# Four of the sixteen context gate tiles of block 3 moved ahead, into the two norms behind the first attention

## The diff under test

Two pairs of context gate tiles (those of heads 0 and 1, called CX0 to CX3) are computed where the two `stay_busy` calls stood, and leave the first group of `context_order`. For that the context gets a norm of its own in the last six steps of the attention: ACT squares it in steps 58 and 59, DVE sums the squares in steps 59 and 60 (three and four additions, each with a drain), PE averages in step 61, ACT takes the inverse root there, DVE multiplies in steps 62 and 63 (four and four), and ACT makes the high parts behind the attention (16 activations); DVE makes the eight low parts (`context_low`) in the layer norm, ahead of feature block 6. The later norm of the context stays, since the other 12 gate tiles and the values use it. POOL splits CX0 behind O4, CX1 behind O5, CX2 behind O6 and CX3 behind O7; their high parts have buffers of their own, so that these splits wait for their load alone. The tiles' places in the load order are behind O8, so the loads of all later tiles move back by four. The finished gates go to DRAM and come back in block 3. There the order of tiles, the places of the key turns, and ACT's order in the chain change: `values(0)` stands ahead of `decays(5)`, the key turn of head 7 behind the last value tile. The diff, without the renaming of semaphores:

```diff
-    first = [("c", i) for i in range(6)]
-    rest = [("v", 0)] + [("c", i) for i in (6, 7, 8)] + [("v", 1)] + [("c", i) for i in (9, 10, 11)]
-    rest += [("v", 2), ("c", 12), ("c", 13), ("v", 3), ("c", 14), ("c", 15)] + [("v", i) for i in range(4, 8)]
+    first = [("c", i) for i in range(CTX_AHEAD, 10)]
+    rest = [("v", 0), ("c", 10), ("c", 11), ("v", 1), ("v", 2), ("c", 12), ("c", 13), ("v", 3), ("c", 14), ("c", 15)]
+    rest += [("v", i) for i in range(4, 8)]
     return first, rest
 
 
 def context_bank(hd):
-    return hd if hd < 2 else 7
+    return {2: 0, 3: 1}.get(hd, 7)
...
-                load_tiles(sp, w0 + RING, n_w)
+                load_tiles(sp, w0 + RING, n_w + n_ahead)
 
             @block.gpsimd
             def _(pool):
-                halve_tiles(pool, w0, n_w)
+                for t in split_first or range(w0, w0 + n_w):
+                    halve_tiles(pool, t, 1)
...
-                    halve_tiles(pool, w0 + n_w, 2)
+                    halve_tiles(pool, w0 + n_w + n_ahead, 2)
...
-                stay_busy(pe, 6, 5 if square_next is None else 4)
+                if fill is None:
+                    stay_busy(pe, 6, 5)
+                else:
+                    fill(pe)
...
+            for i in range(CTX_AHEAD):
+                own_hi[CX0 + i] = as_r(32 + 2 * i, 2)
+            for t in (*range(O0, O0 + 5), CX0, O0 + 5, CX0 + 1, O0 + 6, CX0 + 2, O0 + 7, CX0 + 3, O0 + 8,
+                      CX0 + CTX_AHEAD, CX0 + CTX_AHEAD + 1):
+                split_next(t)
...
-                load_tiles(sp, t, O0 + EARLY + RING - t)
+                load_tiles(sp, t, O0 + RING - t)
+                sp.dma_start(cx_h, d["ctx_t"].rearrange("(k p) n -> p k n", p=P)).then_inc(cx_got, 16)
+                load_tiles(sp, O0 + RING, EARLY)
...
-                halve_tiles(pool, O0, EARLY)
+                halve_tiles(pool, O0, EARLY - 1)
+                halve_tiles(pool, CX0, 1)
+                halve_tiles(pool, O0 + EARLY - 1, 1)
+                halve_tiles(pool, CX0 + 1, 1)
...
+                    if n == NU - 3:
+                        pe.wait_ge(cx_summed_scaled_low, CX_SUMMED)
+                        nc.tensor.matmul(psum[:, 2, CTX:], mean_d, cx_total, start=True, stop=True).then_inc(cx_mean, 1)
...
+                    if n in (NU - 5, NU - 4):
+                        for k in range(1, 4) if n == NU - 5 else range(4, KT):
+                            dve.wait_ge(cx_squared_rooted_high, k + 1)
+                            nc.vector.tensor_tensor(cx_total, cx_sq[:, 0] if k == 1 else cx_total, cx_sq[:, k],
+                                                    ALU.add)
+                            dve.drain()
+                        if n == NU - 4:
+                            dve.drain().then_inc(cx_summed_scaled_low, 1)
+                    if n in (NU - 2, NU - 1):
+                        dve.wait_ge(cx_squared_rooted_high, CX_ROOTED)
+                        for k in range(4) if n == NU - 2 else range(4, KT):
+                            nc.vector.tensor_tensor(cx_h[:, k], cx_h[:, k], cx_scale,
+                                                    ALU.mult).then_inc(cx_summed_scaled_low, 1)
...
+                    if n in (NU - 6, NU - 5):
+                        act.wait_ge(cx_got, 16)
+                        for k in range(4) if n == NU - 6 else range(4, KT):
+                            nc.scalar.activation(cx_sq[:, k], cx_h[:, k], ACT.Square).then_inc(cx_squared_rooted_high, 1)
+                    if n == NU - 4:
+                        nc.scalar.preload_act_table_set(LN_EXP)
+                    if n == NU - 3:
+                        act.wait_ge(cx_mean, 1)
+                        nc.scalar.activation(cx_scale, psum[:, 2, CTX:], ACT.Ln, bias=ccol("eps"))
+                        act.drain()
+                        nc.scalar.activation(cx_scale, cx_scale, ACT.Exp, scale=-0.5)
+                        act.drain().then_inc(cx_squared_rooted_high, 1)
                 high(PAIRS - 1)
+                for k in range(KT):
+                    act.wait_ge(cx_summed_scaled_low, CX_SUMMED + k + 1)
+                    nc.scalar.activation(cx_hi[k], cx_h[:, k], ACT.Identity, scale=a1c[:, k:k + 1], bias=mod3[:, k, 1:2])
+                    nc.scalar.activation(cx_h[:, k], cx_h[:, k], ACT.Identity, scale=a1c[:, k:k + 1],
+                                         bias=mod3[:, k, 1:2])
+                    act.drain().then_inc(cx_squared_rooted_high, 1)
...
+            def context_low(dve, m):
+                if m == KT - 2:
+                    for k in range(KT):
+                        dve.wait_ge(cx_squared_rooted_high, CX_ROOTED + k + 1)
+                        nc.vector.tensor_tensor(cx_lo[k], cx_h[:, k], cx_hi[k].bitcast(F32),
+                                                ALU.subtract).then_inc(cx_summed_scaled_low, 1)
+
+            def context_gate(pe, hd, b):
+                bank_take(pe, b)
+                cx_uses[b] = bk_uses[b]
+                for t in range(2):
+                    w = CX0 + 2 * hd + t
+                    pe.wait_ge(w_split, split_no[w] + 1)
+                    w_hi, w_lo = parts_of(w)
+                    for k in range(KT):
+                        if hd == 0 and t == 0:
+                            pe.wait_ge(cx_summed_scaled_low, CX_SUMMED + KT + k + 1)
+                        last = three(psum[:, b, t * CTX:(t + 1) * CTX], w_hi[:, k], w_lo[:, k], cx_hi[k], cx_lo[k],
+                                     k == 0, k == KT - 1)
+                    last.then_inc(w_used, 1)
...
-                          EARLY, pre_square)
-            w_at[0] = O0 + 9
-            return pre_squared, pre_summed, x_in, x_late_in, shifted
-
-        def hybrid_block(block, squared, summed_k, x_in, x_late_in, shifted):
+                          EARLY, pre_square, before_finish=context_low,
+                          split_first=(O0 + 6, CX0 + 2, O0 + 7, CX0 + 3, O0 + 8), n_ahead=CTX_AHEAD,
+                          fill=lambda pe: context_gate(pe, 0, 6))
...
-                stay_busy(pe, 3, 4)
+                context_gate(pe, 1, 3)
...
+                for hd, b in ((0, 6), (1, 3)):
+                    act.wait_ge(w_used, T0 - CTX_AHEAD + 2 * hd + 2)
+                    nc.scalar.activation(cx_gates[:, hd], psum[:, b], ACT.Copy).then_inc(bk_free[b], 1)
+                for b in (6, 3):
+                    act.wait_ge(bk_free[b], cx_uses[b])
+                act.dma_start(ctx_store.rearrange("h p n -> p h n"), cx_gates).then_inc(cx_stored, 16)
...
-                for hd in range(N_CT // 2):
-                    b = context_bank(hd)
-                    if hd == 2:
+                for i in range(N_CT // 2):
+                    b = context_bank(CTX_AHEAD // 2 + i)
+                    if i == 2:
...
-                load_tiles(sp, t, END + N_CT + RING - t)
+                load_tiles(sp, t, END + RING - t)
+                sp.wait_ge(c_lo_in, KT)
+                for hd in range(CTX_AHEAD // 2):
+                    sp.dma_start(gates_c[hd], ctx_store[hd]).then_inc(cx_back, 16)
+                load_tiles(sp, END + RING, N_CT)
...
-                gate_out_c(0)
-                gate_out_c(1)
+                gate_out_c(2)
+                gate_out_c(3)
...
-                turns_after = {("c", 9): 0, ("c", 11): 1, ("v", 2): 2, ("c", 13): 3, ("v", 3): 4, ("c", 14): 5,
-                               ("v", 5): 6, ("v", 6): 7}
+                turns_after = {("v", 2): 0, ("c", 13): 1, ("v", 3): 2, ("c", 15): 3, ("v", 4): 4, ("v", 5): 5,
+                               ("v", 6): 6, ("v", 7): 7}
...
-                gate_out_c(3)
                 for p in range(KT // 2):
                     pair = (2 * p, 2 * p + 1)
                     for hd in pair:
                         inputs(hd)
-                    if p == 2:
-                        keys(2)
+                    if p >= 2:
+                        keys(2 * p - 2)
                     for hd in pair:
                         logs(hd)
-                    for hd in pair:
-                        decays(hd)
-                    if p == 0:
-                        gate_out_c(4)
-                        keys(0)
-                    elif p == 1:
-                        gate_out_c(5)
-                        keys(1)
+                    if p < 2:
+                        for hd in pair:
+                            decays(hd)
+                        gate_out_c(5 + p)
+                        keys(p)
                     elif p == 2:
-                        gate_out_c(6)
+                        decays(4)
+                        values(0)
+                        gate_out_c(7)
                         keys(3)
-                        keys(4)
-                        values(0)
+                        decays(5)
+                    else:
+                        decays(6)
                         keys(5)
-                        gate_out_c(7)
+                        decays(7)
                 keys(6)
...
```

(47 more changed lines are left out.)

49 lines of the change are left out of this document (28 added, 21 removed).

## The program it belongs to

```python
hc = rmsnorm_3(cx, norm1_w[l]) * (1 + csc1) + csh1
cq, cff, cfb, ci, cg, ca, cb, cgh, cgc = split_proj(hc @ w_in[l])
o_ctx, s_f, s_b = hgrn2_bidir(cq, ci, cff, cfb, lbs[0, l], lbs[1, l], zero_state, zero_state)
o_lat, _, _ = hgrn2_bidir(pq, pi, pff, pfb, lbs[0, l], lbs[1, l], s_f, s_b)
```

## Where the time went without the edit

| | |
|---|---|
| median of 3 runs | 2987.01 us |
| profiled execution, its own time | 2987.36 us |
| its span | 2985.6 us |
| mean granted TensorE clock | 0.998 of full speed |
| busy: PE, PEld | 2951.3 us (99%), 2358.5 us (79%) |
| busy: DVE, ACT, POOL | 1729.5 us (58%), 1052.8 us (35%), 1694.8 us (57%) |

### One profiled run, no edit

One profiled execution on the slowest core, in us unless ns is written; L12 is line 12 of the kernel. 1 busy time (PEld: TensorE's weight loads), 2 busy tenths in 40 slices (PEclk: granted clock), 3 DMA queues, 4 the chain that ended last, 5 costly groups with the idle time before them and its releaser, 6 DMA issues. The chain is left out here.

```text
span 2985.6 us, 45290 instructions
## 1 busy us (share of the span) xinstructions
PE 2951.3 (99%) x17124; PEld 2358.5 (79%) x17124; DVE 1729.5 (58%) x2828; ACT 1052.8 (35%) x2196; POOL 1694.8 (57%) x951
## 2 busy tenths in 40 slices
PE   9999999999999999999999999999999999999998
PEld 7888898777776877777778888888777887788886
DVE  4678794444446054554452255655777998677732
ACT  2120302444434244444441122556888213121111
POOL 7676786555555444444448787750001787666664
PEclk9999999999999999999999999999999999999999
DMA  4247583444432322222236555323433222222221
GB/s 170 95 142 240 200 313 122 156 150 177 149 127 80 105 85 85 75 85 82 77 125 221 202 171 181 109 92 126 140 131 128 92 98 86 92 92 98 93 99 57
DMA packets 112392, 384.35 MB, mean 129 GB/s; under 512 B 13104, under 2 KB 15408, under 8 KB 111920
## 3 DMA queue, kind: packets, MB, share of 16 engines
q1 hardware_dynamic: 99552, 353.57, 34.4%
q10 hardware_dynamic: 12624, 27.89, 2.7%
HBM read 334.23 MB, written 44.56 MB: 127 GB/s over the span
## 5 line engine op out<-in xcount | busy, mean ns | idle before, releaser
L320 PE MATMUL psum<-arena_r,ring_r 128*128 128x512 f32 (+1 forms) x3296 | 1271.4, 386 | 0.0
L318 PE MATMUL psum<-arena_r,arena_r 128*128 128x512 f32 (+1 forms) x3016 | 1183.2, 392 | 10.7 <-POOLq L311 2.7
L319 PE MATMUL psum<-arena_r,arena_r 128*128 128x512 f32 (+1 forms) x3016 | 1160.9, 385 | 0.0
L310 POOL TENSOR_TENSOR ring_r<-ring,arena_r 128x1024 fp32r<-128x1024 f32 x426 | 1064.6, 2499 | 65.2 <-issue 40.9
L308 POOL TENSOR_SCALAR arena_r<-ring 128x1024 fp32r<-128x1024 f32 x426 | 468.0, 1099 | 1067.0 <-PE psum L320 645.5
L320 PEld LDWEIGHTS psum<-arena_r,ring_r 128*128 128x128 f32 x3296 | 619.2, 188 | 126.6
L318 PEld LDWEIGHTS psum<-arena_r,arena_r 128*128 128x128 f32 x3016 | 565.9, 188 | 159.0 <-issue 39.3
L319 PEld LDWEIGHTS psum<-arena_r,arena_r 128*128 128x128 f32 x3016 | 566.4, 188 | 111.5 <-issue 2.9
L1114 DVE SCALAR_TENSOR_TENSOR arena<-arena,con,psum 128x256 f32<-128x256 f32 x64 | 30.7, 480 | 224.6 <-PE psum L1035 224.6
L278 POOL TENSOR_TENSOR ring_r<-ring,arena_r 128x1024 fp32r<-128x1024 f32 x36 | 88.0, 2445 | 113.2 <-ACT arena_r L272 110.9
L1636 DVE SCALAR_TENSOR_TENSOR arena<-arena,con,psum 128x128 f32<-128x128 f32 (+1 forms) x64 | 35.1, 548 | 200.3 <-PE psum L1498 155.5
(11 more groups left out here) (456 smaller groups left out, 4104.1 us busy)
## 6 DMA issues: line engine op xcount, KB each, us to landing
ring<-in_weights SPq DMA_DIRECT2D x463, 512.0 KB, 3.5
ring_r<-half_store SPq DMA_DIRECT2D x72, 512.0 KB, 4.0
arena<-in_mod_rows SPq DMA_DIRECT2D x48, 512.0 KB, 5.3
half_store<-arena_r SPq DMA_DIRECT2D x36, 512.0 KB, 5.3
half_store<-ring_r SPq DMA_DIRECT2D x36, 512.0 KB, 6.0
arena<-in_mod_rows ACTq DMA_DIRECT2D x24, 512.0 KB, 4.8
gate_store<-arena ACTq DMA_DIRECT2D x18, 256.0 KB, 4.0
arena<-in_x_t SPq DMA_DIRECT2D x8, 256.0 KB, 5.8
```

Source lines behind the costliest of these rows:

```text
L310: nc.gpsimd.tensor_tensor(lo_part(t), src, hi_part(t).bitcast(F32), ALU.subtract)
L318: nc.tensor.matmul(out, w_hi, a_hi, start=start, stop=False)
L319: nc.tensor.matmul(out, w_hi, a_lo, start=False, stop=False)
L320: return nc.tensor.matmul(out, w_lo, a_hi, start=False, stop=stop)
```

## Forecast, written ahead of the run

PE, busy 99% of the span, bounds the kernel; added DVE operations make it wait behind POOL. Delays and clock less block 3's 7.7 us sum to +21.05 on 2987.36, forecast 3008 us (own range 3000 to 3014, overall 2985 to 3018).

## On the chip

New time over old: 1.0068, so slower.

The changed kernel takes 3007.73 us (median of 6 runs, 3006.15 to 3009.36), the kernel before 2987.02 (6 runs): ratio 1.0068, 95% interval 1.0055 to 1.0081, slower by 20.7 us. The profiled execution took 3008.82, its span is 3007.1. Lines have moved: L1065 is now L1100, L1129 is L1167, L308 and L310 are L317 and L319, L445 is L455, L2326 is L2433. New are L1199 (the adds of steps 59 and 60), L1207 (the multiplications), L1291 (the low parts).

A forecast was written before the change was run, and what follows sets the result against it.

The forecast's parts named there:

- step 60: Attention step 60: three DVE adds take turns with POOL's splits, so the transposes start late, +5.5 us.
- step 61: Attention step 61: four DVE adds ahead of L1129, one behind a POOL split, delay the transposes, +1.6 us.
- mean: PE's f32 matmul of 256 columns for the context's mean, with DVE's and PE's latency, +0.65 us.
- step 63: Attention step 63: four multiplications and L1129 take turns with the splits of CX2 and O7, +6.0 us.
- layer norm: Layer norm: DVE's eight low parts and later additions take turns with POOL, making the late sum late, +10.4 us.
- clock, counted by itself: PE's granted clock falls behind three stalls, taken as 1 us each, +3 us; bounds 0 and 12.7.
- fills: Gate tile pairs in the two former filling places outlast their slots: +0.1 us for pair 1, +1.5 for pair 2.
- block 3: Block 3's first stage: four gate tiles leave, new waits such as the fifth value tile's take some back, -7.7 us.
- Rival B: Everywhere DVE and POOL meet: they share and slow each other, each added DVE operation costing 1.02 us; 2998 us, chance 0.18.
- Rival C: Attention and norm: POOL's splits fall elsewhere, so added DVE operations run free; 2986 us, not slower, chance 0.17.
- Rival D: As Rival C, and block 3's chain runs 4.7 us ahead, so the fifth value tile does not wait; 2981 us, chance 0.08.
- Rival E: PE's stalls: the lowered clock costs its upper bound, 12.7 us instead of 3; 3018 us, chance 0.07.

The follow-up runs named there:

- e1: Changed kernel with the context's sum of squares (from the second add) and inverse root in PSUM, so these DVE operations read SBUF once: 3001.75 us.
- e3: Changed kernel with POOL splitting CX0 and CX1 behind O8, CX2 and CX3 behind the additions of squares, DVE's work unchanged: 3000.24 us.
- e2: Changed kernel with the context's eight low parts made by POOL, before its additions of squares, instead of by DVE: 2996.03 us.
- e4: Changed kernel without the context's norm ahead; the four gate tiles multiply pieces of their own weights instead: 2984.5 us.
- e6: Changed kernel with `values(0)` ahead of the third head pair's inputs in ACT's block 3 order, not behind `decays(4)`: 3001.58 us.
- e10: Changed kernel with PE running 12 matmuls on constants into bank 5 ahead of the wait for the late sum: 3005.93 us.
- e8: Changed kernel with e1, e2 and e6 put together: 2985.31 us.
- e9: e8 with POOL splitting CX0 behind O5, CX1 behind O6, CX2 and CX3 behind the additions of squares: 2985.98 us.

## Review

### Why the prediction was right

Predicted 3008, measured 3007.7. That the two agree to 0.3 us is luck: single terms miss by up to 2 us each way and cancel, and the changed kernel's own runs lie 3.2 us apart. What the prediction had right is the mechanism and the size of most terms, with what the two profiled executions show (table and rows above):

| term | predicted | measured |
|---|---|---|
| step 60 | +5.5 | +5.1 |
| step 61 | +1.6 | +2.2 |
| mean | +0.65 | +0.45 |
| step 63 | +6.0 | +2.5, and +0.4 at the last `begun` |
| the attention's last low part, L1177 | 0 | +1.2 up to the held mean |
| layer norm | +10.4 | +11.9 |
| clock, counted by itself | +3 | +1.0 behind the norm; +1.7 in block 3 |
| fills | +0.1, +1.5 | 0.0, +1.4 |
| block 3 | -7.7 | -8.2 without that clock, -6.5 with it |
| places that no step names | 0 | +0.5 before step 58, +1.7 between 962 and 1950, -0.3 at the end |

- *The exclusion.* The mechanism stands. In step 60 the adds were forecast to end at 889.6, 892.3 and 893.6 and L1167 at 896.3; they ended together at 893.87 and it at 896.38. e1 shows that one operand in PSUM undoes it, e3 that moving POOL undoes it (T58 to T60), e2 that the norm's stall is the low parts. The Trainium skill, "SBUF — State Buffer", section "SBUF: two separate sides", has it as a lock on a port pair that only an operation with two SBUF inputs (or in a two-port mode) needs; e1's 1.41 us against 4.54 agree.
- *Step 61.* +2.2 for 1.6: L1167 ended at 903.27 and PE, at the lowered clock (0.50 until 900, 0.83 until 904), was only just through with its other work. The two delays lay beside each other, as the bound on the clock had it. By e3 the length of the four adds alone costs 1.4 there.
- *Step 63, mis-sized.* 6.0 was one low part of POOL too many: O6's split fell such that L1167 met a high part (914.23 to 915.27) and ended at 915.55, not 918.5. What the sum left out was the second four multiplications, 6.08 us, which held back the last `begun` (922.06), for which PE waited 0.4; together 2.9. It also put at nothing that CX2 and CX3 move O8's split, which ended at 913.34 before, onto L1177, 1.2 us; e4 shows this without any of the added DVE work.
- *The layer norm.* 11.9 for 10.4: low parts 10.20 us where 8.7 was taken, then L518 with 2.76. Since e6 shows 18.46 for the same code where this execution shows 20.71, the 1.5 us are inside what the turns scatter.
- *The clock.* Its sum, 3 for 2.7, was right by luck: behind step 60 it hid in step 61's wait, behind step 63 the clock did not fall, and behind the fifth value tile's wait (4.16 us, inside the term of block 3) it cost 1.7, which was not foreseen. By e10 the norm's cost 1.4; the table has 1.0, since at full clock pair 1 comes 0.4 sooner behind the late sum (3.97) than the filling did (4.37).
- *Block 3.* The wait for `values(0)` was 4.2 for 4.7, turn 2's 0.3 for 1.5, the last 1.5 for 1.4.
- *The places without a step.* 2 us remain that no run here explains; executions of the changed kernel differ by 3.2.

Rival B (sharing, 2998) priced an added operation at 1.02 us; beside POOL the three adds took 1.6 each, the eight low parts 1.27 and the second four multiplications 1.5. e1 rules out a sharing that slows operations with a PSUM input too; against one of SBUF reads alone stand L1167, L1177 and L518, which end 0.28 and 0.55 behind POOL's instruction. Rival C (2986) names the right condition, but no run meets it with all of the norm in place: e8's 2985.3 has e6's order in it, without which it would be near 2990 (an estimate, 2985.3 and e6's 5); only e4, without the norm, is at 2984.5. Rival D's pace of the chain is not what block 3 waited for; e6 gained its 4.5 by order alone. Rival E's bound on the clock, 12.7, compares with the 2.7 above and what hid in step 61.

### What to carry to other kernels

Before work is moved into DVE's idle time, lay that stretch beside POOL's: here a norm with 23 DVE operations that have two SBUF inputs, of 0.4 to 0.5 us each, cost 23 us (e4), and most of that because POOL was splitting or adding there: PSUM operands (e1) and low parts on POOL (e2) took 17.7 off. One operand in PSUM, another engine, or another place in POOL's list each takes the wait away; but what is moved lets the next such operation meet a split (e1, e9, L1177), so look at the whole list again. And where banks are handed on, the engine that empties them has to do so when the producer arrives, not when its own chain suits.

### What the runs showed of the hardware that was not expected

- Where DVE and POOL alternate, the same list of instructions took 10.20 us in one execution and 9.17 in another (the eight low parts, changed kernel and e6), and L518 behind them 2.76 and 1.48. The kernel's runs lie 3.2 us apart, but those of the kernel before lie 2.0 apart without this, so the turns can be only part of it.
- POOL makes a low part of 256 columns in 0.73 us alone (e2: 0.73 to 1.24 beside DVE); in ten us in which POOL was idle before, eight of them cost the path nothing.
- After a wait of 5.0 us PE ran at a granted clock of 0.50 from 896 to 900, and after one of 2.7 (e1) at 0.60 from 899 to 903; behind the same wait of 2.7 in e8 it was 1.00 from 899 to 903, and behind one of 2.4 (step 63) 1.00 from 915 to 920. What the lowered clock costs differs as well: 1.4 to 2.8 us behind waits of 9.8 to 12.1.
